# Late modulation computed in the scan stage, with the weights as TensorE's stationary operand

## What was changed

The late modulation leaves the combine stage. In the scan stage SyncE loads one 2 MB block a head, TensorE computes half of a block before the head's outputs and half after them, with 128x128 weight blocks as the stationary operand and the two columns of `silu_c` streamed; the results land feature-major in an unused part of the second transpose bank and VectorE adds the bias once, after the last head.

```diff
@@ combine stage
-            ada.add(v)
...
-            for i in range(ADA_ALL - ADA_FIRST):
-                ada.load(sp, i)
...
-            sp.wait_ge(ada.added, 1)
-            sp.dma_start(d["mod"][:, 2 * DC:], late[:]).then_inc(late_stored, 16)
-            sp.wait_ge(late_stored, 16)
...
         @block.tensor
         def _(pe):
-            for i in range(5):
-                ada.multiply(pe, i)
...
-            for i in range(5, ADA_ALL - ADA_FIRST):
-                ada.multiply(pe, i)
-            ada.turn_all(pe)
...
         @block.scalar
         def _(act):
-            act.wait_ge(late_loaded, 48)
-            act.activation(silu_c[:], cs[:].rearrange("p q c -> p c q"), ACT.Silu).then_inc(silu_made, 1)
-            for i in range(4):
-                ada.take(act, i)
             act.wait_ge(dve, at["var"])
             act.activation(rstd[:], rstd[:], ACT.Sqrt).then_inc(rooted, 1)
-            ada.take(act, 4)
...
-                if c % 3 == 1:
-                    ada.take(act, 5 + c // 3)
@@ scan stage
+        ada_sums = tr[1][:, 2:4].rearrange("p a t -> p (a t)")[:, 0:8 * DC].rearrange("p (n q) -> p n q", q=2)
+        LATE = ADA_ALL - ADA_FIRST
...
+            def load_ada(i):
+                need(sp, ada_products, i - 1)
+                sp.dma_start(w_ada[i % 2][:], d["w_ada_2"][ADA_FIRST + i]).then_inc(w_ada_loaded[i % 2], 16)
+
             load_f(0)
             load_qi(0)
             load_gate(0)
+            sp.dma_start(cs[:, 0], d["c_2"]).then_inc(late_loaded, 16)
+            sp.dma_start(cs[:, 1], d["c_ctx_2"]).then_inc(late_loaded, 16)
+            sp.dma_start(b_ada[:], d["b_ada_2"][:, 2 * DC:]).then_inc(late_loaded, 16)
+            load_ada(0)
             for p in PERIODS:
...
+                if 0 < p + 1 < LATE:
+                    load_ada(p + 1)
...
+            sp.wait_ge(late_made, 1)
+            sp.dma_start(d["mod"][:, 2 * DC:], late[:]).then_inc(late_stored, 16)
+            sp.wait_ge(late_stored, 16)
...
             act.activation(lb[:], lb[:], ACT.Sigmoid).then_inc(lbs, 1)
+            act.wait_ge(late_loaded, 48)
+            act.activation(silu_c[:], cs[:].rearrange("p q c -> p c q"), ACT.Silu).then_inc(silu_made, 1)
...
+            def modulate(i, part):
+                if head(i + 1):
+                    AG.after(pe, "v1", i + 1)
+                pe.wait_ge(silu_made, 1)
+                pe.wait_ge(w_ada_loaded[i % 2], 16 * (i // 2 + 1))
+                for j in (2 * part, 2 * part + 1):
+                    for c in range(DC):
+                        last = pe.matmul(ada_sums[:, i * ADA_COLS // P + j], w_ada[i % 2][:, c, j * P:(j + 1) * P], silu_c[:, c],
+                                         start=c == 0, stop=c == DC - 1)
+                if part:
+                    last.then_inc(ada_products, 1)
+
...
                 if head(p):
                     updates(p, 1)
+                    modulate(p, 0)
                     outputs(p)
+                    modulate(p, 1)
                     sums(p)
...
+            ve.wait_ge(late_loaded, 48)
+            ve.wait_ge(ada_products, LATE)
+            ve.tensor_tensor(late[:], ada_sums, b_ada[:].unsqueeze(2).to_broadcast([P, 4 * DC, 2]), ALU.add).then_inc(late_made, 1)
```

More of the change, by code:

```diff
@@ L1283, in combine_phase @@
         mod = s.sb("mod", [P, 2 * DC, 2])
[L1284 to L1287, removed]
+        eps = s.sb("eps", [P, 1])
         w1 = s.sb("w1", [P, DC])
@@ L1296, in combine_phase @@
             "made", "dve_steps", "rooted", "swapped", "taken", "squared", "stored"))
-        late_loaded, silu_made, scaled, shifted, late_stored = (s.sem(n) for n in ("late_loaded", "silu_made", "scaled", "shifted", "late_stored"))
-        ada = Modulation(s, d["w_ada_2"], range(ADA_FIRST, ADA_ALL), s.ps("ada_bank", [P, ADA_COLS]), s.ps("ada_turn", [P, 8 * DC]),
-                         silu_c, late, b_ada, two, silu_made)
+        scaled, shifted = s.sem("scaled"), s.sem("shifted")
         block = s.block()
@@ L1347, in _ @@
             sp.dma_start(xT[:, :, SEQ:], d["ctxT"].rearrange("(c p) t -> p c t", p=P)).then_inc(ctx_loaded, 16)
-            sp.dma_start(cs[:, 0], d["c_2"]).then_inc(late_loaded, 16)
-            sp.dma_start(cs[:, 1], d["c_ctx_2"]).then_inc(late_loaded, 16)
-            sp.dma_start(b_ada[:], d["b_ada_2"][:, 2 * DC:]).then_inc(late_loaded, 16)
-            for i in range(ADA_ALL - ADA_FIRST):
-                ada.load(sp, i)
             sp.wait_ge(taken, DC)
@@ L1366, in _ @@
             pool.memset(ones[:], 1.0).then_inc(made, 1)
-            pool.memset(two[:], 0.0).then_inc(made, 1)
             pool.memset(eps[:], RMS_EPS).then_inc(made, 1)
-            pool.wait_ge(made, 4)
-            pool.affine_select(out=two[:], in_=two[:], compare_op=ALU.not_equal, fill=1.0, base=0,
-                               pattern=[[-1, 2]], channel_multiplier=1).then_inc(made, 1)
+            pool.wait_ge(made, 3)
             pool.affine_select(out=ident[:], in_=ident[:], compare_op=ALU.not_equal, fill=1.0, base=0,
@@ L1381, in _ @@
         def _(pe):
-            for i in range(5):
-                ada.multiply(pe, i)
-            pe.wait_ge(made, 6)
+            pe.wait_ge(made, 4)
             pe.wait_ge(dve, at["normed"])
@@ L1395, in _ @@
                 pe.matmul(sumc[:], ones[:], sq[:, c % 2, SEQ:], start=c == 0, stop=c == DC - 1).then_inc(swapped, 1)
-            for i in range(5, ADA_ALL - ADA_FIRST):
-                ada.multiply(pe, i)
-            ada.turn_all(pe)
         @block.scalar
         def _(act):
-            act.wait_ge(late_loaded, 48)
-            act.activation(silu_c[:], cs[:].rearrange("p q c -> p c q"), ACT.Silu).then_inc(silu_made, 1)
-            for i in range(4):
-                ada.take(act, i)
             act.wait_ge(dve, at["var"])
             act.activation(rstd[:], rstd[:], ACT.Sqrt).then_inc(rooted, 1)
-            ada.take(act, 4)
             act.wait_ge(ctx_loaded, 16)
-            act.wait_ge(made, 6)
+            act.wait_ge(made, 4)
             for c in range(DC):
@@ L2340, in scan_phase @@
         zeros = s.sb("zeros", [P, 4, DENSE])
+        cs, silu_c = s.sb("cs", [P, 2, DC]), s.sb("silu_c", [P, DC, 2])
+        late, b_ada = s.sb("late_mod", [P, 4 * DC, 2]), s.sb("b_ada", [P, 4 * DC])
+        w_ada = [s.sb(f"w_ada{n}", [P, DC, ADA_COLS]) for n in range(2)]
+        w_ada_loaded = [s.sem(f"w_ada_loaded{n}") for n in range(2)]
+        late_loaded, silu_made, ada_products, late_made, late_stored = (s.sem(n) for n in (
+            "late_loaded", "silu_made", "ada_products", "late_made", "late_stored"))
         gates_cleared = s.sem("gates_cleared")
```

## What the kernel has to compute

```python
mod = jax.nn.silu(c) @ w_ada[l] + b_ada[l]
mod_c = jax.nn.silu(c_ctx) @ w_ada[l] + b_ada[l]
sh1, sc1, g1, sh2, sc2, g2 = jnp.split(mod[:, None, :], 6, axis=-1)
...
h = _modulate(_rmsnorm(x, norm1_w[l]), sh1, sc1)
...
x = x + g1 * mix
x = x + g2 * _peer(_modulate(_rmsnorm(x, norm2_w[l]), sh2, sc2), ...)
```

## Where the time went without the edit

| what | value |
|---|---|
| time, median of 3 runs | 4813.44 us (4809.01 to 4823.42) |
| span of the profiled execution | 4896.1 us |
| TensorE matmuls busy | 4375.2 us (89%) |
| TensorE weight loads busy | 3668.7 us (75%) |
| VectorE busy | 3227.6 us (66%) |
| ScalarE busy | 1998.2 us (41%) |
| combine stage, first instruction to the next stage's first load | 1601.5 to 1725.5 us |
| scan stage, first instruction to the merge stage's first load | 2993.2 to 3286.9 us |

### Its profile

The page is one execution under the profiler, slowest core; times in us unless marked ns, Lnnn a source line. Parts: engine busy times, 40 slices in busy tenths (PEclk is TensorE's granted clock), DMA queues, the critical chain, the costliest instruction groups (busy, mean ns, idle before and its releaser), DMA issues. The chain is left out here.

```text
span 4896.1 us, 61528 instructions
## 1 busy us (share of the span) xinstructions
PE 4375.2 (89%) x22856; PEld 3668.7 (75%) x22856; DVE 3227.6 (66%) x4519; ACT 1998.2 (41%) x2349; POOL 907.0 (19%) x820
## 2 busy tenths in 40 slices
PE   8978999999999589999699996769778888879998
PEld 3346777777777178878599996658666788779998
DVE  6127888888888322233488885654566885469997
ACT  1116677776776201111355655543322332223333
POOL 1010000000000100000000002000257737755552
PEclk9988999999999789999799997559888999989999
DMA  8348999999997633244200105323333357789997
GB/s 348 121 163 341 370 366 365 369 366 368 369 370 293 244 136 112 102 135 146 91 29 29 40 16 202 111 81 136 124 106 98 113 175 265 256 333 409 407 408 257
DMA packets 291800, 1073.57 MB, mean 219 GB/s; under 512 B 45732, under 2 KB 98548, under 8 KB 237780
## 3 DMA queue, kind: packets, MB, share of 16 engines
q1 hardware_dynamic: 228916, 860.83, 47.7%
q0 software_dynamic: 62688, 210.11, 11.5%
HBM read 915.19 MB, written 155.60 MB: 219 GB/s over the span
## 5 line engine op out<-in xcount | busy, mean ns | idle before, releaser
L1171 DVE TENSOR_TENSOR moe_low<-moe_raw,moe_high 128x2048 fp32r<-128x2048 f32 x256 | 574.5, 2286 | 55.9 <-ACT moe_high L1079 53.0
L84 PE MATMUL peer_bank<-kept_t_high,peer_high 128*128 128x384 f32 (+1 forms) x1152 | 419.1, 364 | 94.9 <-DVE peer_low L3023 54.8
L1079 ACT ACTIVATE moe_high<-moe_raw 128x2048 fp32r<-128x2048 f32 x256 | 478.0, 1905 | 3.3 <-DMA moe_raw<-w_gate_up 3.3
L3336 ACT ACTIVATE peer_high<-peer_raw 128x1024 fp32r<-128x1024 f32 x272 | 287.5, 1057 | 368.2 <-DMA peer_raw<-expert_v 298.2
L86 PE MATMUL peer_bank<-kept_t_high,peer_low 128*128 128x384 f32 (+1 forms) x1152 | 412.4, 358 | 23.3 <-issue 22.6
L85 PE MATMUL peer_bank<-kept_t_low,peer_high 128*128 128x384 f32 (+1 forms) x1152 | 411.4, 357 | 21.3 <-issue 20.8
L3023 DVE TENSOR_TENSOR peer_low<-peer_raw,peer_high 128x1024 fp32r<-128x1024 f32 x272 | 332.0, 1221 | 141.0 <-ACT peer_high L3336 113.5
L3258 POOL DMA_INDIRECT gate_matrix<-peer_whole_gate,peer_cell x336 | 386.0, 1149 | 154.9 <-issue 108.1
L84 PE MATMUL peer_bank<-peer_hidden_high,peer_high 128*128 128x384 f32 x1024 | 343.5, 335 | 26.4 <-DVE peer_hidden_low L3133 26.4
L85 PE MATMUL peer_bank<-peer_hidden_low,peer_high 128*128 128x384 f32 x1024 | 343.2, 335 | 0.0
L86 PE MATMUL peer_bank<-peer_hidden_high,peer_low 128*128 128x384 f32 x1024 | 343.1, 335 | 0.0
(11 more groups left out here) (584 smaller groups left out, 10718.6 us busy)
## 6 DMA issues: line engine op xcount, KB each, us to landing
moe_raw<-w_gate_up SPq DMA_DIRECT2D x256, 1024.0 KB
moe_raw<-w_down SPq DMA_DIRECT2D x128, 1024.0 KB
peer_raw<-expert_u SPq DMA_DIRECT2D x128, 512.0 KB
peer_raw<-expert_v SPq DMA_DIRECT2D x128, 512.0 KB
rows<-mix_zero POOLq DMA_DIRECT2D x12, 2048.0 KB
zin_only_w<-w_in SPq DMA_DIRECT2D x48, 512.0 KB, 3.8
gate_matrix<-gla_zeros POOLq DMA_DIRECT2D x32, 768.0 KB
hidden<-peer_gelu SPq DMA_DIRECT2D x128, 192.0 KB
```

The source lines that it names most:

```text
L84: pe.matmul(out, wh, xh, start=start, stop=False)
L1079: act.activation(high[:, gu_slot[j]], raw[:, gu_slot[j]], ACT.Copy).then_inc(gu_high, 1)
L1171: v.tensor_tensor(low[:, slot], raw[:, slot], high[:, slot].bitcast(F32), ALU.subtract).then_inc(gu_low, 1)
L3336: act.activation(high[:, k % 4], raw[:, k % 4], ACT.Copy).then_inc(cut_high, 1)
```

## Timing with the edit

New time over old: 1.0063, so slower.

The kernel after takes 4845.18 us (median of 4 runs, 4841.24 to 4849.16) against 4814.23 us before: the ratio is 1.0063, 95% interval 1.0050 to 1.0075, so the change costs about 31 us.

A forecast was written before the change was run, and what follows sets the result against it. It took ScalarE's queue to hold the combine stage (36 us saved) and the moved products' weight loads on TensorE to lengthen the scan stage (86 us added): 4813 - 36 + 86, rounded down for overlap to 4860 us, range 4828 to 4885.

The forecast's parts named there:

- 75, 8 and 5 us: Scan stage: added cost of the first seven heads, the last head, and the start of the stage; summed to about 86 us.
- The price of a product: Scan stage, TensorE: 0.44 us a product whatever it streams, two weight loads each; 7.0 us for 16 products, half a head's share.
- That the clock would stay low: Scan stage, TensorE: denser work would not lift the clock, since ten fully busy microseconds of such loads stood at 0.50.
- The forecast's other way: Scan-stage rival: denser TensorE work brings full clock, halving loads and outputs; time near 4785 us; no own chance, faster overall 0.10.
- The wait at the start of a head's share: Scan stage: a head's first half of products waits for the value copy, which ends at 3095.2.
- The cost of a head: Scan stage: about 10.8 us more a head, next key transposes following at 3121.6; 75 us for the first seven.
- First head, last head and the start of the stage: Scan stage: last head about 8 us, start about 5 us for three small loads and a Silu; first head within the seven.
- the reading of the combine stage: Combine stage: ScalarE's queue, Sqrt behind four row copies, idles VectorE 27.34 us; 26 us back there, about 36 us saved in all.
- The tail behind the scaling of the tokens: Combine stage's end: last modulation block, turning and store issue only at 1721.82, after scaling ends at 1707.0; some 13 us back.
- the loss from a cold start of the transposes and sums: Combine stage: TensorE, no longer kept busy by modulation, starts transposes and sums at the low clock; about 3 us lost.
- the ten such microseconds that the forecast went by: Evidence against the full-clock rival: ten fully busy TensorE microseconds of such weight loads stood at clock 0.50.

## Afterwards

### Why the prediction was right, and where it was not

Forecast were 4860 us, range 4828 to 4885, and slower as the likeliest outcome; measured were 4845.18 us. The main cause of the measured outcome: the late modulation is in TensorE's list in either stage, and it costs TensorE more in the scan stage than it did in the combine stage. In the combine stage its products kept TensorE busy for 57.7 us, and taking it out gave back 43.8 us; in the scan stage it added 96.3 busy us to TensorE, of which the stage could hide only 21.1, so it grew by 75.2 us. With the scan stage's part alone, the combine stage as before, the kernel took 4892.78 us; with one product in eight left in the scan stage and everything else in place it took 4782.88 us. Two slips in the forecast's own sums changed little: 75, 8 and 5 us make 88 and not the 86 that it added, and from the start of a head's key transposes before, 3110.65, to the 3121.6 that it worked out for the end of the added work are 10.95 us and not 10.8.

**The price of a product was right.** It was taken from other products with 128x128 fp32 weights in that stage: 16 loads in 3.53 us, so 7.0 us for 16 products, one half of a head's share, whatever they stream. The halves took 6.90 and 6.95 us for 32 loads, with two columns streamed where the rows it was read from stream 64. The Trainium skill, "TensorE: Matmul & The Clock Gate", section "Step-by-step: what each phase is for", says that a weight load's time scales with the number of weight columns; the trace agrees for equal columns, 0.22 us a load on average in both, with 128 weight columns in both. Between column counts it shows less than that rule: in the combine stage of before, at a clock of 1.00, the loads of 128 columns for the sums were recorded with 0.19 us each and the modulation's loads of 2 columns with 0.085 us (median), a factor of about 2 for 64 times the columns.

**That the clock would stay low was right.** The last half of the last head in the kernel after, then windows over two halves of the products there and over one modulation block in the combine stage of before (busy us and instructions of PE, PEld, DVE, ACT and POOL, then the granted clock as a share of 2.4 GHz, DMA share, GB/s):

```profile
3297.26 4.77 PEld L2592 LDWEIGHTS gla_transposes<-gla_silu_c,gla_w_ada 128*128 128x128 f32 x32
```

```profile
3064.80:3071.70 6.90, 6.88 (x33) 6.88 (x33) 6.51 (x15) 0.00 (x0) 0.00 (x0) 0.50 0.67 258
...
3297.20:3301.90 4.70, 4.70 (x35) 4.70 (x34) 1.29 (x2) 3.00 (x4) 0.00 (x0) 0.76 0.00 0
```

```profile
1648.40:1656.20 7.80, 7.03 (x16) 1.30 (x17) 0.00 (x0) 0.59 (x1) 0.00 (x0) 1.00 0.75 269
```

A block of eight times 512 columns streamed took 7.03 us at a clock of 1.00 (2.4 GHz), and 13.85 us as 32 stationary blocks at 0.50 (1.2 GHz). That last half, which ran partly at the full clock (0.76 on average), took 4.8 us. So, by an estimate that halves the time when the clock doubles, the price per block is about the same at equal clocks (13.85 / 2 = 6.9 us), and it is the low clock of the scan stage that doubles it; no run had the whole stage at the full clock. The forecast's other way, the denser work lifting the whole stage to the full clock, did not happen: 0.56 on average in both traces.

**The wait at the start of a head's share was read rightly.** The forecast let the products begin behind ScalarE's value copy. TensorE waited 20.9 us for it over seven heads, and with the first half placed between the two halves of the outputs, where the copy is done already, the kernel took 4824.38 us, 20.8 us less. What the forecast did not see is that TensorE had waited in every such head before too, 27.0 us over seven heads in the middle of the outputs, for VectorE's last states: placed there, the half fills that wait, and placed ahead of the outputs it puts one for the copy in its stead. With one product in eight left, the wait for the copy was as long (23.7 us) and the whole stage grew by only 9.7 us, so its price depends on the products that stand behind it. Why the copy must be waited for is a matter of the shared PSUM bank: the Trainium skill, "PSUM — Partial Sum Buffer", section "PSUM bank collisions raise a hardware error", says that a TensorE write and a ScalarE read of the same partitions of one bank must not overlap, whatever the columns. No run here let them overlap, or took that wait away without moving the products.

**The cost of a head was a little too high.** Forecast were 10.8 us a head, 75 us for seven. From the first head's output to the last one's the stage grew from 231.4 to 297.0 us, 9.4 for each of the seven heads that follow the first. Five of them took 33.9 us before, at an average clock of 0.55; after, three took 44.2 us, at 0.50 to 0.54, which is 10.3 more, and four took 40.0 to 41.6 us. Three of these four had more of the full clock in them (0.58 to 0.62), and the fourth (0.52) prepares no next head. The sum had put the same price on every head. First head, last head and the start of the stage cost 9.6 us (75.2 - 65.6) where about 13 were forecast.

**The step that failed is the reading of the combine stage.** The forecast said that ScalarE's queue held the work up, since VectorE's reciprocal idled 27.34 us for a Sqrt behind four row copies. With the Sqrt moved ahead of the copies the kernel before took 4816.75 us against 4814.73, no change beyond the noise: the reciprocal's wait fell to 0.34 us, and VectorE waited 30.13 us for the transposes instead. In the trace of before TensorE's first five modulation blocks stood ahead of the transposes: the first began at 1639.1, when its weights had come from DRAM, the others followed with 0.8 us between them, and the transposes came right behind the fifth at 1678.75. The Trainium skill, "TensorE: Matmul & The Clock Gate", section "Step-by-step: what each phase is for", has matmuls stay in program order; the trace of the run with the Sqrt moved agrees, the transposes waited behind the blocks with their operand 29 us old. That the size came out near all the same, 30.5 us against 26, is luck: the change took the modulation out of both lists at once. How much of the 30.5 us an earlier load of the weights would have given, no run shows. The tail behind the scaling of the tokens shrank by 14.4 us against 13, and the loss from a cold start of the transposes and sums 1.0 us against 3, so the stage gave 43.8 us against 36.

### What to carry to other kernels

A wait that ends at one engine shows who came last at that step, not who holds the stage: before a gain is booked on it, follow the next step's engine and see whether its own list would have been free by then. Work moved into another stage is priced at that stage's clock and in that stage's order: here the same block cost 7.0 us of TensorE in one stage and 13.9 in the other, and only a fifth of it found idle time. (The block's operands changed places too; by the estimate above that makes little difference at equal clocks.) Where such work must wait for a shared bank, put it at a point of the list where that wait is over anyway and where the engine would otherwise wait for something else; one such move was worth 20.8 us.

### What the runs showed of the hardware

TensorE can be 100% busy by the profile and stay at the low clock (0.50, 1.2 GHz); the ten such microseconds that the forecast went by are part of a longer stretch. In the stage after the combine stage, 20.7 us of nothing but 128x128 loads with 32 columns streamed stood at 0.50 (trace of before), and a half of the products above, 6.9 us, did the same. The modulation of the combine stage, with 512 columns streamed, began at 0.50 and ran at 0.98 on average from 1641.9 to the end of its first block. Why the one rose and the other did not, no run here shows.

```profile
1736.30:1757.00 20.70, 20.70 (x97) 20.70 (x98) 17.72 (x24) 0.01 (x1) 0.00 (x0) 0.50 0.19 77
```

Loading 16 MB of weights in the scan stage beside its own transfers cost at most 9.7 us, the growth of the stage with all the loads and one product in eight: a 2 MB block landed 10 us after its issue (median in the trace of after), and none of the waits of TensorE, VectorE or ScalarE there ends at one.
